# First units fed without the norm, wide joint products for 32 more units, and the compression's weight tiles set between other units' tiles

**Profiler page.** One profiled execution on the slowest core, in us unless ns is written; L12 is line 12 of the kernel. 1 busy time (PEld: TensorE's weight loads), 2 busy tenths in 40 slices (PEclk: granted clock), 3 DMA queues, 4 the chain that ended last, 5 costly groups with the idle time before them and its releaser, 6 DMA issues.

```text
span 2605.5 us, 34849 instructions
## 1 busy us (share of the span) xinstructions
PE 2567.4 (99%) x14868; PEld 2252.7 (86%) x14868; DVE 1610.7 (62%) x1747; ACT 1196.5 (46%) x1356; POOL 207.1 (8%) x222
## 2 busy tenths in 40 slices
PE   6999999999999999999999999999999999999998
PEld 5989998888998889999777988888888888888887
DVE  6555566555455665699765455555577764577754
ACT  3444444444434455443554343344455543455543
POOL 3600011110000020000000000000010100010100
PEclk8999999999999999999999999999999999999999
DMA  6566545555555766565556556666555555555554
GB/s 213 182 207 204 166 138 185 181 188 161 161 175 178 255 200 209 180 197 182 182 196 198 186 157 207 210 208 212 194 193 180 186 185 194 194 192 181 184 187 146
DMA packets 352890, 490.69 MB, mean 188 GB/s; under 512 B 8416, under 2 KB 227168, under 8 KB 352224
## 3 DMA queue, kind: packets, MB, share of 16 engines
q1 hardware_dynamic: 340976, 463.96, 54.3%
q10 hardware_dynamic: 10736, 21.37, 2.6%
q0 software_dynamic: 1024, 3.15, 0.4%
HBM read 484.25 MB, written 4.19 MB: 187 GB/s over the span
## 4 chain that ended last, share of the span: by engine, by line
PE 97%; DVE 2%; ACT 0%; issue 0%; DMA 0%; DVEq 0%; ACTq 0%
PE bank L589 24%; PE bank L591 24%; PE bank L590 24%; PE bank L652 13%; PE bank L653 6%; DVE sq L1650 1%; PE bank L755 1%; PE bank L742 0%; PE bank L663 0%; PE bank L706 0%; PE bank L740 0%; PE bank L880 0%; PE bank L856 0%; PE bank L741 0%; PE bank L707 0%
## 5 line engine op out<-in xcount | busy, mean ns | idle before, releaser
L1414 DVE TENSOR_TENSOR w_lo<-w_raw,w_hi 128x2048 fp32r<-128x2048 f32 (+1 forms) x442 | 998.9, 2262 | 731.3 <-ACT w_hi L912 730.9
L912 ACT ACTIVATE w_hi<-w_raw 128x2048 fp32r<-128x2048 f32 (+2 forms) x445 | 837.7, 1885 | 697.7 <-PE bank L591 564.6
L652 PE MATMUL bank<-hn,w_hi 128*128 128x512 f32 x1408 | 498.0, 399 | 0.1
L653 PE MATMUL bank<-hn,w_lo 128*128 128x256 f32 x1408 | 395.4, 281 | 0.0
L652 PEld LDWEIGHTS bank<-hn,w_hi 128*128 128x128 f32 x1408 | 264.6, 188 | 66.4 <-DVE hn L1887 0.4
L589 PE MATMUL bank<-h_hi,w_hi 128*128 128x256 f32 x1040 | 297.7, 286 | 15.4 <-DVE h_lo L1418 15.4
L590 PE MATMUL bank<-h_lo,w_hi 128*128 128x256 f32 x1040 | 295.4, 284 | 0.0
L591 PE MATMUL bank<-h_hi,w_lo 128*128 128x256 f32 x1040 | 295.3, 284 | 0.0
L653 PEld LDWEIGHTS bank<-hn,w_lo 128*128 128x128 f32 x1408 | 266.0, 189 | 0.1
L589 PEld LDWEIGHTS bank<-h_hi,w_hi 128*128 128x128 f32 x1040 | 200.6, 193 | 17.5 <-issue 9.6
L590 PEld LDWEIGHTS bank<-h_lo,w_hi 128*128 128x128 f32 x1040 | 200.7, 193 | 0.0
(11 more groups left out here) (362 smaller groups left out, 4446.1 us busy)
## 6 DMA issues: line engine op xcount, KB each, us to landing
w_raw<-w_in SPq DMA_DIRECT2D x168, 1024.0 KB, 5.2
w_raw<-w_up SPq DMA_DIRECT2D x88, 1024.0 KB, 5.1
w_raw<-w_down SPq DMA_DIRECT2D x40, 1024.0 KB, 5.1
w_raw<-w_merge SPq DMA_DIRECT2D x32, 1024.0 KB, 5.5
w_raw<-w_nsa_out SPq DMA_DIRECT2D x16, 1024.0 KB, 5.1
w_raw<-w_out SPq DMA_DIRECT2D x16, 1024.0 KB, 5.1
w_raw<-w_mem_kv SPq DMA_DIRECT2D x16, 1024.0 KB, 5.4
w_raw<-w_o SPq DMA_DIRECT2D x16, 1024.0 KB, 5.1
```

Of the source, the lines that this page charges most:

```text
L652: e.matmul(bank[:, :], hi[:, kk, cols], mv.both[:, a + kk, :], start=a + kk == 0, stop=True, skip_group_check=True)
L653: m = e.matmul(bank[:, T:], lo[:, kk, cols], mv.hi[:, a + kk, :], start=False, stop=True, skip_group_check=True)
L912: e.activation(hi, src, ACT.Copy).then_inc(S["w_hi"], 1)
L1414: e.tensor_tensor(lo, src, hi.bitcast(F32), ALU.subtract).then_inc(S["w_lo"], 1)
```

**Starting point.**

- time, median of 3 runs (lowest to highest): 2603.03 us (2602.75 to 2608.98)
- profiled execution: time / span: 2607.45 us / 2605.5 us
- TensorE (PE) busy: 2567.4 us, 99% of the span, 14868 matmuls
- VectorE (DVE) busy: 1610.7 us, 62%
- ScalarE (ACT) busy: 1196.5 us, 46%
- GpSimd (POOL) busy: 207.1 us, 8%
- DMA: 490.69 MB, mean 188 GB/s
- chain that ended last: PE 97%, DVE 2%

**Computes.**

```python
h = rmsnorm(x, norm_w)
proj = h @ w_in
(u_pool, g_pool, q, kc_raw, vc_raw, k_sel, v_sel, k_win, v_win, g_nsa, g_br) = split(proj)
y_a = (pool_mixer(u_pool) * silu(g_pool)) @ w_pool_out
kc = rope(compress(kc_raw, cmp_pe_k, cmp_w1_k, cmp_w2_k), cmp_pos)
vc = compress(vc_raw, cmp_pe_v, cmp_w1_v, cmp_w2_v)
o_nsa = nsa_attention(rope(q), kc, vc, rope(k_sel), v_sel, rope(k_win), v_win, sigmoid(g_br))
y_b = (o_nsa * silu(g_nsa)) @ w_nsa_out
gm = sigmoid(h @ w_merge + b_merge)
x = x + (gm[0] * y_a + gm[1] * y_b) @ w_out

def compress(kraw, pe, w1, w2):          # 15 overlapping blocks of 32 tokens, 4 heads
    hdn = silu(einsum("bnlhd,ldf->bnhf", blocks(kraw) + pe, w1))
    return einsum("bnhf,fe->bnhe", hdn, w2)
```

**Change tried.**

- The four first units (`raw`) are fed with x times the norm's gain, split into `h0`, and their results are multiplied by the reciprocal root of the mean square afterwards (`raw_scale`). The sum of squares and `h` itself are made while these units run. The first tile is loaded and split in two halves, x in quarters between the tiles, and all first splits run on VectorE instead of GpSimd.
- 32 units (12 `rope`, 4 `gpool`, 4 `upool`, 8 `gnsa`, 4 `qm`) take the `joint` form. ScalarE copies the right half out of the bank (`right_out`), VectorE adds it to the left half (`join`), and the rest of the evacuation follows. The joint form, that of `ff` too, now runs a tile's eight wide matmuls first and its eight narrow ones behind them.
- The compression (`cmp`) and the gates (`gates`) take one matmul of 512 columns for each chunk, with the hi and lo parts stacked in the 128 weight columns, in place of three of 256.
- The four tiles of each `cmp` unit no longer stand in a row: each is put between two tiles of other units, and they collect in the bank `OB`, not in one of the three banks that the other units take in turn.
- Four steps move: `kb_add` of the keys behind the fourth `raw` unit, the second `cmp` unit three query units later, the chunked attention's steps one tile later, `hn_col` and `hn_std` one tile later.

```diff
+        class Stacked:
+
+
+            def __init__(self, both, n, made):
+                self.both = both
+                self.hi, self.lo = self.both[:, :, 0:n], self.both[:, :, 64:64 + n]
...
+        class Whole:
+
+
+            def __init__(self, name, kb, nk, made):
+                self.both = at(name, kb, [P, 2, nk, T], F32R)
+                self.hi, self.lo = self.both[:, 0, :, :], self.both[:, 1, :, :]
+                self.made = made
+
+            def parts(self, k):
+                return self.both[:, :, k, :]
 
         class Joint:
...
+        x_sb = at("x", RX, [P, KD, T])
...
+        h0 = Split("x_gain", RB, RB + 16, KD, lambda k: ("h0_lo", k + 1))
...
-        h = Split("h", RA, RA + 16, KD, lambda k: ("h_lo", k // 2 + 1))
+        h = Whole("h", RA, KD, lambda k: ("h_lo", k // 2 + 1))
...
-        kbs = [Split("kb", RD, RD + 8, CMP_BLOCK, lambda k: ("kb_lo", min(k + 2, CMP_BLOCK - 1) // 8 + 1), N_BLOCKS, P - N_BLOCKS)]
...
+        kbs = [Stacked(kb_both, N_BLOCKS, lambda k, s=s: ("kb_lo", 4 * s + k // 8 + 1)) for s in range(2)]
...
+                if form == "blocks":
+                    between.append((view[:, a:min(a + step, nk), :], len(units), a))
+                    continue
                 tiles.append((view[:, a:min(a + step, nk), :], len(units), a))
-            LAST[name, i] = len(tiles) - 1
-            units.append((name, i, moving, form, n, len(uses)))
-            uses.extend((len(units) - 1, o) for o in range(2 if n == WIDE or form == "joint" else 1))
+                LAST[name, i] = len(tiles) - 1
+                if between and len(tiles) % 2 == 0:
+                    tiles.append(between.pop(0))
+                    LAST[units[tiles[-1][1]][:2]] = len(tiles) - 1
...
-                unit("raw", 2 * s + u, w_in, rows, col + u * UNIT, h)
+                unit("raw", 2 * s + u, w_in, rows, col + u * UNIT, h0)
         for i in range(4):
-            unit("rope", i, w_in, rows, (C_KS, C_KW)[i // 2] + i % 2 * UNIT, h)
+            unit("rope", i, w_in, rows, (C_KS, C_KW)[i // 2] + i % 2 * UNIT, h, "joint")
         unit("cmp", 0, w1[0], (0, CMP_BLOCK * HEAD_DIM), 0, kbs[0], "blocks")
...
             unit("v_tok", i, w_in, rows, (C_VS, C_VW)[i], h, "token", WIDE)
         unit("gates", 0, A["w_gates"], rows, 0, h, "narrow", N_GATES)
...
+            if u == 4:
                 unit("cmp", 1, w1[1], (0, CMP_BLOCK * HEAD_DIM), 0, kbs[1], "blocks")
-            unit("rope", 4 + u, w_in, rows, C_Q + u * UNIT, h)
+            unit("rope", 4 + u, w_in, rows, C_Q + u * UNIT, h, "joint")
         for j in range(4):
-            unit("gpool", j, w_in, rows, C_GPOOL + j * UNIT, h)
+            unit("gpool", j, w_in, rows, C_GPOOL + j * UNIT, h, "joint")
...
                 unit("mix", j - 1, A["pool_mix"][j - 1], (0, UNIT), 0, pooled[j - 1])
-            unit("upool", j, w_in, rows, C_UPOOL + j * UNIT, h)
+            unit("upool", j, w_in, rows, C_UPOOL + j * UNIT, h, "joint")
...
-            unit("gnsa", c, w_in, rows, C_GNSA + c * UNIT, h)
+            unit("gnsa", c, w_in, rows, C_GNSA + c * UNIT, h, "joint")
...
-                    unit("qm", u, w_in2, rows, C2_QM + u * UNIT, xn)
+                    unit("qm", u, w_in2, rows, C2_QM + u * UNIT, xn, "joint")
...
-        before = [("h_ms", 0), ("h_std", 0), ("split", 0), ("h_apply", 0), ("split", 1), ("h_apply", 1), ("split", 2),
-                  ("h_apply", 2), ("h_apply", 3)]
+        before = [("h0_split", 0), ("split_half", 0), ("split_half", 1), ("h0_split", 1), ("h0_split", 2), ("split", 1), ("h0_split", 3),
+                  ("h_sum", 0), ("split", 2)]
...
-        for s, t in enumerate((LAST["raw", 1], LAST["cmp", 0])):
+        place(1, "h_ms", 0)
+        place(1, "h_std", 0)
+        for u in range(4):
+            place(LAST["raw", u], "raw_scale", u)
+        for q in range(4):
+            place(2 + q, "h_apply", q)
+        for s, t in enumerate((LAST["raw", 3], LAST["cmp", 0])):
             place(t, "kb_add", s)
...
+        for i in range(12):
+            place(LAST["rope", i] + 1, "rope_turn", i)
...
+            steps += [(t + 3 * c + d + 1, c, name) for d, name in enumerate(("h2_bias", "h2_score", "h2_exp", "h2_prob", "h2_flip", "h2_val"))]
         for t, c, name in sorted(steps):
...
-        place(LAST["wo", 3] + 2, "hn_col", 0)
-        place(LAST["wo", 3] + 2, "hn_std", 0)
+        place(LAST["wo", 3] + 2, "hn_diag", 0)
+        place(LAST["wo", 3] + 3, "hn_col", 0)
+        place(LAST["wo", 3] + 3, "hn_std", 0)
...
-            for t in range(N_TILES):
+
+            load_quarter(0)
+            half = TILE_K // 2
+            e.dma_start(parts_of(0)[0][:, 0:half, :], tiles[0][0][:, 0:half, :]).then_inc(S["d_half"], 16)
+            e.dma_start(parts_of(0)[0][:, half:, :], tiles[0][0][:, half:, :]).then_inc(S["d_raw0"], 16)
+            load_quarter(1)
+            load_quarter(2)
+            for t in range(1, N_TILES):
                 if t >= SLOTS:
                     e.wait_ge(S[lo_ready(t - SLOTS)[0]], lo_ready(t - SLOTS)[1])
                 e.dma_start(parts_of(t)[0], tiles[t][0]).then_inc(S[f"d_raw{t % SLOTS}"], 16)
                 if t == 1:
+                    load_quarter(3)
+                if t == 2:
+                    e.dma_start(vecs[:, KD:], A["vecs"][:, KD:]).then_inc(S["d_vec"], 16)
                     e.dma_start(consts[:, EARLY:], A["consts"][:, EARLY:]).then_inc(S["d_const"], 16)
...
-                for o in range(1 if form in ("blocks", "narrow") else 2):
+                if form in ("blocks", "narrow"):
                     for kk in range(nk):
                         k = a + kk
+                        chunk_there(mv, k)
+                        if form == "blocks":
+                            rows_, cols_ = mv.both[:, k, :], w_parts[t % SLOTS][:, :, kk * n:(kk + 1) * n]
+                        else:
+                            rows_, cols_ = w_hi[t % SLOTS][:, kk * P:(kk + 1) * P], mv.parts(k)
+                        m = e.matmul(halves(bank), rows_, cols_, start=k == 0, stop=True, skip_group_check=True)
+                    m.then_inc(S["tile"], 1)
+                    return
+                for o in range(2):
+                    for kk in range(nk):
...
                             e.wait_ge(S[sig], v)
                     for kk in range(nk):
                         chunk_there(mv, a + kk)
-                        e.matmul(bank[:, :], hi[:, kk, cols], mv.both[:, a + kk, :], start=a + kk == 0, stop=True, skip_group_check=True)
+                        e.matmul(halves(bank), hi[:, kk, cols], mv.parts(a + kk), start=a + kk == 0, stop=True, skip_group_check=True)
+                    for kk in range(nk):
                         m = e.matmul(bank[:, T:], lo[:, kk, cols], mv.hi[:, a + kk, :], start=False, stop=True, skip_group_check=True)
...
+            def right_out(name, i):
+                n = SUMS.index((name, i))
+                for o in range(2):
+                    bank, (full, count) = wide_bank(name, i, o)
+                    e.wait_ge(S[full], count)
+                    if n:
+                        e.wait_ge(S["joined"], 2 * n)
+                    e.copy(rights[name][:, o, :], bank[:, T:]).then_inc(S["right"], 1)
+
...
-            def rope_out(i, z):
+            def join(name, i, dst):
+                for o in range(2):
+                    e.wait_ge(S["right"], joined(name, i) - 1 + o)
+                    e.tensor_tensor(dst[:, o, :], wide_bank(name, i, o)[0][:, 0:T], rights[name][:, o, :], ALU.add).then_inc(S["joined"], 1)
+
+            def join_rows(name, i, z, dst, low, n):
+                e.wait_ge(S["right"], joined(name, i))
+                e.tensor_tensor(dst, z[0:n, 0, :], dst, ALU.add).then_inc(S["joined"], 1)
+                e.wait_ge(S["joined"], joined(name, i) - 1)
+                e.tensor_tensor(dst, dst, low, ALU.add).then_inc(S["joined"], 1)
+
+            def rope_out(i):
+                join("rope", i, pair((k_sel, k_win)[i // 2], i % 2) if i < 4 else pair(q1, i - 4))
+
...
+            def h0_split(q):
+                for k in range(4 * q, 4 * q + 4):
+                    e.wait_ge(S["h0_hi"], k + 1)
+                    e.scalar_tensor_tensor(h0.lo[:, k, :], x_sb[:, k, :], vec("norm_w", k), h0.hi[:, k, :].bitcast(F32), ALU.mult,
+                                           ALU.subtract).then_inc(S["h0_lo"], 1)
+
+            def raw_scale(u):
+                bank, full = bank_of("raw", u)
+                e.wait_ge(S["tile"], full)
+                if u == 0:
+                    e.wait_ge(S["rstd"], 1)
+                e.tensor_tensor(pair(raw_c[u // 2], u % 2), halves(bank), rstd.unsqueeze(1).broadcast_to([P, 2, T]),
+                                ALU.mult).then_inc(S["raw"], 1)
+
```

More of the change, by code:

```diff
@@ L199, in two_blocks, with __init__ @@
         class Split:
[L202 to L205, removed]
+            def __init__(self, name, kb_hi, kb_lo, nk, made):
```

(122 more changed lines are left out.)

131 lines of the change are left out of this document (77 added, 54 removed).

**Outcome.** The edit saved 1.3% of the run time.

| | before | after |
|---|---|---|
| time, median (lowest to highest) | 2605.09 us (2602.75 to 2608.98) | 2570.76 us (2570.54 to 2573.44) |
| ratio, 95% interval | | 0.9867 (0.9855 to 0.9878) |
| profiled execution: time / span | 2607.45 / 2605.5 us | 2573.44 / 2571.6 us |

The change takes 34.3 us off, 1.3%. The profiled execution before is 2.4 us above its median and the one after 2.7 us, so the two traces differ by 33.9 us, nearly as the medians do. Each experiment's trace is of one execution too, and its distance from the changed kernel's trace can be some us off that of the medians.

The account below looks back on a forecast made before the run. TensorE was taken to bound the kernel everywhere but in its first 50 us. Terms of 12 + 9 + 11 + 13 = 45 us, less about 4 us for new waits, gave 41 us: 2562 us, between 2538 and 2586.

Parts of the forecast that it names:

- The start: First 50 us: products of x alone can start near 10 us; about 20 of 33 lost us stay lost, 13 us gained.
- The other explanation: Start, an experiment's rival: GpSimd splits tripled VectorE's times; moving them alone gains 11 us or more; no chance given.
- The compression and the gates: 64 compression and 16 gate chunks: columns fall from 768 to 512, 11 us gained.
- The forecast's rival: 32 units: short compression tiles and two-step joins cost some 2 us each, ending near 2625 us; slower had chance 0.03.
- The joint form of the 32 units: 1024 pairs: one matmul of three saved, no columns; 6 to 21 us gained, say 12.
- The grouping in the feed-forward: 1408 feed-forward pairs: wide and narrow matmuls grouped gain 0 to 21 us, say 9.
- New waits: Longer way from last gnsa unit to the o_lo wait, and short compression tiles: about 4 us lost.

**Why the prediction was right, and where its terms were off.**

The forecast was 2562 us, 41 us less than the 2603.03 us known then; measured were 2570.76 us, 34.3 us less than the 2605.09 us of the kernel before with a fourth execution counted. The kernel became faster because TensorE, which is busy 99% of the span, started 14 us earlier and streamed fewer columns in the compression and the gates, and because in the 32 units that take the joint form a pair (a chunk of 128 weight rows for 128 output columns) takes 10 ns less with one wide and one narrow matmul than with three narrow ones. Undone one at a time in the changed kernel, these three parts gave 14.5 us back (norm and loads ahead of the first products again), 8.8 us (256 columns more for each of the 80 chunks) and 11.0 us (three narrow matmuls in the 32 units). That this is 34.3 us, the whole gain, to the tenth is chance: the executions behind each of the three spread over 2.5 to 4.4 us, and the grouping of wide and narrow matmuls gained something beside them while new waits and a lower clock took about as much.

- **The start: forecast 13 us, measured 15.2 us before the first rope unit.** The step was right: products of x alone needn't wait for squares, root and h. The first product began at 8.9 us instead of 22.8 us. With the norm and x's loads back in front it began at 18.9 us, and 12.4 of the 15.2 us were gone. The other explanation, GpSimd's splits beside VectorE, fell: with those splits on VectorE alone the kernel took 2605.36 us against 2604.47, though VectorE's multiplications for h fell from 1288 to 480 ns. The Trainium skill (SBUF — State Buffer, "Who interferes with whom") calls the port pair that VectorE and GpSimd share an exclusive lock; those two means agree with it, but it wasn't what TensorE waited for.
- **The compression and the gates: forecast 11 us, 8.8 us when 256 columns were put back.** This is the only place where columns go away (768 to 512 for each chunk). With the columns back, 1.5 us of TensorE's waits for split weights went as well, so the columns alone are worth about 10 us, an estimate from these two numbers, and the forecast's size was right. The forecast's rival, that short tiles would starve TensorE, is real but was met by the placement: with the compression's tiles in a row the kernel took 2583.65 us, 12.9 us more, and 9.8 us of new waits for split weights stood in the trace.
- **The joint form of the 32 units: forecast 12 us, measured 10.2 us by stages (11.0 by medians).** It takes a third of these units' matmuls away, but the columns stay at 768 for a pair; so it is worth 10 ns of 360. VectorE's and ScalarE's added work cost TensorE no more than some short waits; the busy share of VectorE rose from 62 to 64%.
- **The grouping in the feed-forward (wide matmuls first, then the narrow ones): forecast 9 us, measured 5.6 us between the two traces.** This is the first mis-sized term. The forecast took 0.218 us for a matmul of 512 columns, the mean of a stretch that also held shorter ones, and added 0.119 us for a narrow one, 0.337 us. From start to start the wide ones of other stages follow at 0.227 us, and the grouped pair takes 100/287 = 0.348 us, against 100/284 = 0.352 us before. Even the 5.6 us hang on the execution: with the same feed-forward code as before and only the first splits moved, one half ran at 100/289 = 0.346 us, and the grouping is 1.1 us better than that. With wide and narrow ones by turns again in the changed kernel, the 32 units included, the median was 7.4 us longer (2578.13 us) and the fastest execution 2.9 us.
- **New waits: forecast 4 us, measured about 5 us, and 2.8 us of lower clock on top.** This is the second mis-sized term. The way from the last gnsa unit to the split output is 1 us longer (3.8 against 2.8 us); split weights and other short waits cost 2 to 3 us between rope and gate units; TensorE's wait for the softmax of the chunked attention, whose steps lie one tile later, grew by 1.5 us (4.8 against 3.3 us). No run puts those steps back alone, so that they are the cause isn't shown. Moving the last norm's column sum by a tile gained nothing: the first three feed-forward units took 37.3 us, 37.4 before. The forecast had no term for the clock: behind the wait for the split output the same 60 matmuls took 16.5 us, 13.7 before. Part of that is chance in the trace before: with only the first splits moved, where this wait is as long as before, they took 15.3 us.

So every step of the argument held in its sign; 41 became 34 because the grouping was worth 3.4 us less, the joint form 2 us less and waits and clock took 4 us more, against 2 us more at the start.

**What to carry to other kernels.**

Where TensorE is busy all the time, count the columns that it streams, not its matmuls: here a third of a unit's matmuls bought 10 ns of 360, a third of a chunk's columns 110 ns (8.8 us for 80 chunks). A linear scale (here the norm's reciprocal root) can be applied after the product, so that the first matmuls wait only for data. When a tile's products become shorter than its load and split, set it between longer ones; in a row such tiles cost 12.9 us here.

**What the runs showed of the hardware that was not expected.**

**Two paces of one sequence.** Wide and narrow matmuls by turns (512 and 256 columns) settle, for nearly a whole half of the feed-forward, at 289 or at 284 pairs in 100 us, with no wait and the full clock in either; in two of the three traces with this order the first half ran at the fast pace and the second at the slow one, in the third both at the slow one. Eight of a kind in a row gave 287 in each of the other five. What picks the pace stays open. The Trainium skill (TensorE: Matmul & The Clock Gate, "Back-to-back issue gap") gives 518 cycles for an isolated gap of 512 columns at full clock, 0.216 us; these fp32r matmuls follow at 0.227 us, so here the trace decides.

**A drop of the clock behind a wait, and none behind its like.** After TensorE's wait for the split output of the first attention (3.8 us) the profiled execution of the changed kernel shows the granted clock, the column behind POOL, at half (1.2 instead of 2.4 GHz) in the first line here and back at full within the second; the third is a later stretch:

```profile
750.00:755.00 5.00, 4.37 (x10) 3.47 (x11) 5.00 (x9) 4.40 (x6) 0.00 (x0) 0.50 0.04 15
755.00:760.00 5.00, 5.00 (x20) 4.03 (x19) 1.90 (x1) 0.81 (x1) 0.00 (x0) 0.85 0.35 99
...
840.00:845.00 5.00, 5.00 (x24) 4.14 (x23) 4.87 (x5) 1.49 (x1) 0.00 (x0) 1.00 1.01 354
```

The 60 first matmuls behind the wait took 16.5 us, 13.7 us before, where the clock stayed at 1.00. It isn't the longer wait alone: with only the first splits moved to VectorE that wait was as long as before, 2.8 us, and the same 60 matmuls took 15.3 us. Of the eight traces only that of the kernel before has no drop there; the others took 15.3 to 16.5 us. With the compression's tiles in a row it is alike: 5.0 us of waits in the first unit (the longest 3.5 us) brought the clock down to 0.83 on the mean of 20 us, 4.9 us in the second (the longest 2.9 us) left it at 1.00. The Trainium skill (TensorE: Matmul & The Clock Gate, "The HAM clock gate") has the array's clock at half by default and after idleness, and calls the number of slow matmuls at a kernel's start variable from run to run. The traces agree with the first, and with such variation in the middle of a kernel too: one wait of equal length was answered by a drop in one execution and by none in another. What decides it stays open.
